# The 64-token stages of a two-layer hybrid transformer on eight cores: unsplit fp32 weights through two column halves of TensorE

### What is the reference?

```python
def rms_norm(x, g, eps=EPS):
    xf = x.astype(jnp.float32)
    y = xf * lax.rsqrt(jnp.mean(xf * xf, axis=-1, keepdims=True) + eps)
    return (y * g.astype(jnp.float32)).astype(x.dtype)

def swiglu(x, w_gate, w_up, w_down):
    return (jax.nn.silu(x @ w_gate) * (x @ w_up)) @ w_down

    for l in range(DEPTH):
        h = h + 0.5 * swiglu(rms_norm(h, ffn1_norm[l]), ffn1_w_gate[l], ffn1_w_up[l], ffn1_w_down[l])
        hn = rms_norm(h, mix_norm[l])
        ...
        else:
            h = h + swa_mixer(hn, swa_w_qkv[o], swa_b_qkv[o], swa_sinks[o], swa_w_out[o], swa_b_out[o],
                              cos_p, sin_p, k_valid)
        h = h + 0.5 * swiglu(rms_norm(h, ffn2_norm[l]), ffn2_w_gate[l], ffn2_w_up[l], ffn2_w_down[l])
    h = rms_norm(h, final_norm)
    return h[:, BLOCK:]
```

### Which lines change?

What it does:

- The 82 units are no longer split. `first_late_unit` is now the first unit of w_sq; `Splits` stops there. TensorE reads the raw buffers directly, and waits for the landing.
- A unit is multiplied in fp32 with 64 stationary columns: the left half of its 1024 columns goes to PSUM partitions 0 to 63, the right half to 64 to 127. Both `moving_rows` and `own_gate_up` do so. `w_gu3` is laid out anew by the host: four feature tiles in a group, in a unit 512 gate and 512 up columns of one 128-row block (the last group has two tiles, so 256 and 256 columns of two blocks). 22 pair tiles become 6.
- `turn_rows` transposes the copied rows, 128 columns at a time: four transposes where eight stacking matmuls stood, and four or two for a group of gate/up. The norm's factor is now one per token, that is per partition of these rows, and ACT applies it in its copy (`scale=rstd[...]`). DVE's `go`, POOL's `po` and `act_own`, and all splits of activations go; DVE multiplies Silu by the PSUM rows straight into `act_own`.
- Column sums of the 64 tokens are doubled to both halves (`own_sums`). After the last two row stages DVE sums the squares over the eight blocks (`own_sum`), and the final norm is one matmul with ones that sums and spreads at once, DVE's mean on 64 columns and POOL's power on 64 columns (`own_rstd`).
- The landing places are 28: h (2), tab, raw_spare, the ring of 9, raw_tails, tails of the split buffers (3), the split buffers themselves (8), xg (3), in this order. A place of a direct unit is free again once TensorE has used it (`used`).

```diff
-RAW_LATE = 10
+N_LATE = 19
+LATE_EARLY, LATE_TAILS, LATE_DOWN, LATE_VALUE = 4, 4, 4, 7
+GROUP = 4
+HALF_ROW = D // 2
...
-    first_late_unit = len(units)
+    first_late_unit = q_tile.units[0]
...
-    late = [ring + i for i in range(RAW_LATE)] + [(at_ring + i) % ring for i in range(ring)]
+    late = [ring + i for i in range(N_LATE)]
+    late[LATE_EARLY:LATE_EARLY] = [(at_ring + i) % ring for i in range(ring)]
...
-                    sp.wait_ge(lo_ready, un["before"] + 1)
+                    sp.wait_ge(used if units[un["before"]]["direct"] else lo_ready, un["before"] + 1)
...
-                if i < 3:
-
-                    sp.wait_ge(used, v_tile.last_unit + 1)
-                elif i < 5:
+                if i < 2:
 
                     sp.wait_ge(xg_lo_ready, KD * 2)
-                elif i < 6:
+                elif i < 3:
 
                     sp.wait_ge(placed, proj.placed)
-                elif i < 9:
+                elif i < LATE_EARLY:
+
+                    sp.wait_ge(pv_done, DH)
+                elif i == LATE_EARLY:
+
+                    sp.wait_ge(lo_ready, k_tile.units[0])
+                elif i < LATE_EARLY + LATE_TAILS + LATE_DOWN:
 
                     sp.wait_ge(used, k_tile.units[0])
                 else:
 
-                    sp.wait_ge(lo_ready, k_tile.units[0])
+                    sp.wait_ge(used, v_tile.last_unit + 1)
...
                 for k, u in enumerate(t.units):
-                    pe.wait_ge(lo_ready, u + 1)
-                    if wait_for is not None:
-                        pe.wait_ge(wait_for[0], wait_for[1] + k + 1)
-                    for n, wt in enumerate((w_hi, w_lo)):
-                        for bank in range(2):
-                            mm = pe.matmul(tiles_ps[t.pair][:, bank, :],
-                                           stationary[:, k, :, :].rearrange("p c n -> p (c n)"),
-                                           wt[u % W_SLOTS][:, bank * 512:(bank + 1) * 512],
-                                           start=k == 0 and n == 0, stop=k == len(t.units) - 1 and n == 1)
+                    pe.wait_ge(landed[units[u]["slot"]], landing[u])
+                    if ready_at and k in ready_at:
+
+                        pe.wait_ge(aux_out, ready_at[k])
+                    for half in range(2):
+                        mm = pe.matmul(tiles_ps[t.pair][half * OWN:(half + 1) * OWN, 0, :], stationary[:, k, :],
+                                       raw_columns(u, half * HALF_ROW, HALF_ROW),
+                                       start=k == 0, stop=k == len(t.units) - 1)
                     mm.then_inc(used, 1)
...
-                for d in range(KD):
-                    mm = pe.matmul(aux_ps[a % 2][:, 0, d * OWN:(d + 1) * OWN], row_raw[:, d * P:(d + 1) * P], stack,
-                                   start=True, stop=True)
+                for i in range(n):
+                    mm = pe.transpose(turned_rows(a, n)[:, :, i, :], rows_in[:, i * P:(i + 1) * P], ident)
                 mm.then_inc(aux_full, 1)
...
+                    n_cols, in_unit = t.n * P, GROUP // t.n
+                    for i, u in enumerate(t.units):
+                        pe.wait_ge(landed[units[u]["slot"]], landing[u])
+                        for j in range(in_unit):
+                            k = i * in_unit + j
...
+                            for half in range(2):
+                                mm = pe.matmul(tiles_ps[t.pair][half * OWN:(half + 1) * OWN, 0, 0:n_cols],
+                                               xg_own[:, k, :], raw_columns(u, (2 * j + half) * n_cols, n_cols),
+                                               start=k == 0, stop=k == KD - 1)
...
-                while self.next < len(units) and self.next - W_SLOTS <= u:
+                while self.next < n_split and self.next - W_SLOTS <= u:
...
+                    act.activation(own_raw[t.o % 2][:, 0:t.n * P], tiles_ps[t.pair][:, 0, 0:t.n * P], ACT.Copy,
+                                   scale=rstd[:, 0:1]).then_inc(tile_out, 1)
...
+                step(dve.tensor_tensor(own_sq[:, :, :], row_h, row_h, ALU.mult))
+                dve.tensor_reduce(own_sum[:, :], own_sq[:, :, :].rearrange("p d n -> p n d"), AX.X, ALU.add
+                                  ).then_inc(squared, 1)
...
+                    dve.wait_ge(silu_ready, st.f0 + n + 1)
+                    dve.tensor_tensor(act_own[:, t.index:t.index + t.n, :], so[n % 2][:, 0:t.n, :],
+                                      turned_rows(a, t.n)[:, 1, :, :], ALU.mult).then_inc(aux_out, 1)
...
+                    elif st.kind == "final":
+                        pool.wait_ge(aux_out, st.stats["a"] + 1)
+                        pool.tensor_tensor(own_rstd[:, :], own_mean[:, :], minus_half.to_broadcast([P, OWN]), ALU.pow
+                                           ).then_inc(rstd_ready, 1)
```

More of the change, by code:

```diff
@@ L921, in own_gate_up @@
                     tile_free(t)
-                    for part, u in enumerate(t.units):
-                        pe.wait_ge(lo_ready, u + 1)
-                        for k in range(KD // 2):
-                            kk = part * KD // 2 + k
-                            if n == 0:
-                                pe.wait_ge(own_lo_ready, KD + kk + 1)
-                            for i, wt in enumerate((w_hi, w_lo)):
-                                mm = pe.matmul(tiles_ps[t.pair][:, 0, 0:2 * P],
-                                               xg_own[:, kk, :, :].rearrange("p c n -> p (c n)"),
-                                               wt[u % W_SLOTS][:, k * 2 * P:(k + 1) * 2 * P],
-                                               start=kk == 0 and i == 0, stop=kk == KD - 1 and i == 1)
-                        mm.then_inc(used, 1)
@@ L942, in own_stats, with final_spread @@
             def own_stats(st):
                 pe.wait_ge(squared, st.stats["squared"])
[L945 removed]
+                pe.wait_ge(aux_out, st.stats["a"] - 1)
+                own_sums(st.stats["a"], own_sum[:, :], 0).then_inc(aux_full, 1)
+            def final_spread(st):
+                pe.wait_ge(squared, st.stats["squared"])
+                pe.wait_ge(aux_out, st.stats["a"] - 1)
+                pe.matmul(aux_ps[st.stats["a"] % 2][:, 0, 0:OWN], ones, own_sum[:, :], start=True, stop=True
+                          ).then_inc(aux_full, 1)
@@ L994, in split_hi @@
                     act.wait_ge(used, u - W_SLOTS + 1)
-                _, raw, hi, _ = shaped(u)
-                act.activation(hi, raw, ACT.Copy).then_inc(hi_ready, 1)
+                act.activation(w_hi[u % W_SLOTS][:, 0:units[u]["width"]], raw_of(u), ACT.Copy).then_inc(hi_ready, 1)
             splits = Splits(split_hi)
@@ new lines, in window_attention, with gate, take @@
+                act.activation(o_own[0:64, :, :], tiles_ps[0][0:64, 0, :].rearrange("p (d n) -> p d n", d=KD), ACT.Copy
+                               ).then_inc(s_out, 1)
+            def own_gate_up(st):
+                def gate(n):
+                    t = st.tiles[n]
+                    a = t.jobs[0]["a"]
+                    act.wait_ge(aux_full, a + 1)
+                    if n >= 2:
+                        act.wait_ge(aux_out, st.tiles[n - 2].jobs[0]["a"] + 1)
+                    act.activation(so[n % 2][:, 0:t.n, :], turned_rows(a, t.n)[:, 0, :, :], ACT.Silu
+                                   ).then_inc(silu_ready, 1)
+                def take(n):
+                    t = st.tiles[n]
@@ L1224, in _ @@
+                for n in range(len(st.tiles)):
+                    take(n)
+                    if n:
+                        gate(n - 1)
+                gate(len(st.tiles) - 1)
             splits.upto(-W_SLOTS)
```

323 lines of the change are left out of this document (141 added, 182 removed).

### What did one profiled run look like?

The page is one execution under the profiler, slowest core; times in us unless marked ns, Lnnn a source line. Parts: engine busy times, 40 slices in busy tenths (PEclk is TensorE's granted clock), DMA queues, the critical chain, the costliest instruction groups (busy, mean ns, idle before and its releaser), DMA issues.

```text
span 1088.5 us, 18451 instructions; the slowest of 8 cores (1084.5 to 1088.5 us)
## 1 busy us (share of the span) xinstructions
PE 1036.1 (95%) x7470; PEld 988.9 (91%) x7470; DVE 701.0 (64%) x977; ACT 503.0 (46%) x843; POOL 218.6 (20%) x203
## 2 busy tenths in 40 slices
PE   5999999999999999998899999999999999868996
PEld 5999999999999999998577899999999999748973
DVE  5544542244444545657655899977698877767995
ACT  5422331232232223213544666665566665647993
POOL 0000000000001330000011354442344442101980
PEclk9999999999999999999999999999999999988999
DMA  9533433233243213213001977885577875599994
GB/s 251 153 97 91 121 100 78 62 95 97 86 126 100 78 59 97 79 30 97 20 22 57 279 242 216 253 270 173 167 232 222 261 262 164 163 300 267 281 294 146
DMA packets 66291, 168.36 MB, mean 155 GB/s; under 512 B 5152, under 2 KB 31776, under 8 KB 66080
## 3 DMA queue, kind: packets, MB, share of 16 engines
q1 hardware_dynamic: 66208, 167.20, 51.2%
HBM read 166.92 MB, written 0.26 MB: 154 GB/s over the span
## 4 chain that ended last, share of the span: by engine, by line
PE 81%; DVE 9%; issue 5%; DMA 2%; ACT 1%; POOL 1%; SPq 0%; POOLq 0%; DVEq 0%; ACTq 0%
PE tile L558 41%; PE tile L566 21%; PE tile L568 10%; DVE w_lo L1278 5%; PE aux L771 1%; PE tile L930 1%; DMA h<-x_t 1%; DMA raw<-w_gu 1%; PE aux L576 1%; PE tile L739 1%; PE aux L586 1%; PE aux L759 1%; ACT w_hi L996 1%; DVE neg_max L1525 0%; PE aux L690 0%
## 5 line engine op out<-in xcount | busy, mean ns | idle before, releaser
L996 ACT ACTIVATE w_hi<-raw 128x1024 fp32r<-128x1024 f32 (+2 forms) x173 | 183.3, 1062 | 357.1 <-PE tile L558 324.2
L558 PE MATMUL tile<-xg,w_hi 128*128 128x264 f32 x1760 | 289.6, 287 | 11.6 <-DVE xg L1288 10.8
L558 PEld LDWEIGHTS tile<-xg,w_hi 128*128 128x128 f32 x1760 | 245.8, 191 | 12.2 <-issue 11.5
L1278 DVE TENSOR_TENSOR w_lo<-raw,w_hi 128x1024 fp32r<-128x1024 f32 (+2 forms) x173 | 220.2, 1274 | 50.7 <-ACT w_hi L996 47.6
L566 PE MATMUL tile<-xg_near,w_hi 128*128 128x416 f32 x720 | 217.1, 367 | 2.6 <-DVE xg_near L1288 2.6
L568 PE MATMUL tile<-xg_near,w_lo 128*128 128x208 f32 x720 | 186.3, 259 | 0.0
L558 PE MATMUL tile<-xg,w_lo 128*128 128x264 f32 x880 | 178.4, 285 | 0.0
L1278 DVE TENSOR_TENSOR w_lo<-raw_more,w_hi 128x1024 fp32r<-128x1024 f32 (+1 forms) x90 | 125.5, 1400 | 21.6 <-ACT w_hi L996 19.3
L566 PEld LDWEIGHTS tile<-xg_near,w_hi 128*128 128x128 f32 x720 | 135.0, 188 | 3.7 <-DVE xg_near L1288 3.1
L568 PEld LDWEIGHTS tile<-xg_near,w_lo 128*128 128x128 f32 x720 | 137.6, 191 | 0.0
L558 PEld LDWEIGHTS tile<-xg,w_lo 128*128 128x128 f32 x880 | 136.7, 190 | 0.0
(11 more groups left out here) (261 smaller groups left out, 1457.6 us busy)
## 6 DMA issues: line engine op xcount, KB each, us to landing
raw<-w_gu SPq DMA_DIRECT2D x92, 512.0 KB, 4.3
raw_more<-w_gu SPq DMA_DIRECT2D x62, 512.0 KB, 4.8
raw<-w_dn SPq DMA_DIRECT2D x31, 704.0 KB, 5.1
raw_more<-w_dn SPq DMA_DIRECT2D x17, 704.0 KB, 5.9
raw<-w_ab SPq DMA_DIRECT2D x17, 512.0 KB, 3.8
raw<-w_abo SPq DMA_DIRECT2D x8, 512.0 KB, 4.2
w_tails<-w_gu SPq DMA_DIRECT2D x7, 512.0 KB, 7.9
raw_late<-w_gu SPq DMA_DIRECT2D x6, 512.0 KB, 11.3
```

Source lines behind the costliest of these rows:

```text
L558: mm = pe.matmul(pair[:, bank, 0:HALF_T], wt, x[:, part, bank * HALF_T:(bank + 1) * HALF_T], start=start and n == 0, stop=stop and n == 2)
L996: act.activation(hi, raw, ACT.Copy).then_inc(hi_ready, 1)
L1278: dve.tensor_tensor(lo, raw, hi, ALU.subtract).then_inc(lo_ready, 1)
```

### How long did it take before?

| | us |
|---|---|
| median of 3 runs | 1091.58 (1091.34 to 1094.36) |
| span of the profiled execution, slowest core (core 4) | 1088.5 |
| spans of the eight cores | 1084.5 to 1088.5 |
| own time of the profiled execution | not recorded apart; the median of the runs is 3.1 above the span |

### What did the forecast say?

Transfers and DVE's split bound the kernel closely, with transfers (the last landing) deciding after the change. Span 1088.5 - 23.8 + 2.7 = 1067.4 us, plus 3.1 from span to median: 1070 us; own range 1057 to 1077 us.

### What happened to the run time?

Run time went down by 1.6%.

| | before | after |
|---|---|---|
| median of the runs, us | 1092.01 (4 runs) | **1074.78** (4 runs, 1074.19 to 1075.64) |
| ratio, with its 95% interval | | 0.984 (0.9825 to 0.9855) |
| span of the profiled execution, slowest core, us | 1088.5 | 1072.7 (core 4) |
| its own time, us | not recorded apart | 1074.5 |
| last matmul of w_dn3 ends, us | 1077.6 | 1054.0 |

What follows compares the result with a forecast made beforehand.

Steps and rivals of the forecast that it cites:

- the last landing decides: Late weight units: transfers at 1.78 us a unit set the end, last landing 1052.9 us, last matmul 1053.8, -23.8 us.
- both ends of 1.61 and 1.84: Bounds for a unit's transfer time, taken as 1.78 us: best 1.61 us, worst 1.84 us.
- Nothing starves: Load queue after 926 us: 28 places free early enough that transfers of units 12 to 81 never pause.
- Side by side: TensorE's units: the matmuls of the two column halves run at once, 0.93 us a unit.
- The 0.09 us of issue: Cost of four instruction issues, added to 0.85 us of matmul to give 0.93 us a unit.
- The rival of one after the other: TensorE's units: the two halves run serially, 1.79 us a unit, 1133 us in all; chance 0.14.
- The rival of uncovered weight loads: TensorE's units: loads never hide behind the other half's matmul, 1.17 us a unit, 1082 us in all; chance 0.12.
- TensorE's own end: TensorE alone, from gate/up at 976.1 us, would end at 1045.4 us, 8 us before the last landing allows.
- the five pieces: Work before gate/up: w_sq waits -1.6, its turn -2.5, attention splits -2.0, output subtraction -0.6, w_swo -3.1; start 9.8 us earlier.
- The clock: If TensorE falls to 1.2 GHz while waiting, a unit takes 1.71 us, under 1.78: at most +0.8 us.
- The end: After the last matmul: +2.7 us in sum, with the power on 64 columns at 5.9 us (+5.0) and the reduction +0.7.
- The lower bound: GpSimd's final power on 64 columns: at least 1.14 us, as a plain 128x64 multiplication, making the end -2.1 us.

Runs made afterwards that it cites:

- experiment 4: Changed kernel, each matmul of the 64-token stages moving 256 instead of 512 columns after a tile's first unit, loads unchanged: 1075.35 us, ratio 0.9842.
- experiment 5: Changed kernel, each of the last 12 units (w_dn3) loading only half its bytes, TensorE multiplying as many columns: 1065.91 us, ratio 0.9759.
- experiment 6: Changed kernel with the four early landing places put behind the ring, so w_sq waits for ring buffers as before: 1082.09 us, ratio 0.9907 to before.
- experiment 7: Changed kernel with 20 landing places instead of 28, the eight split buffers left unused: 1089.34 us, ratio 0.997 to before.
- experiment 8: Kernel before, with its splitting and 19 places, but w_sq loaded first to early late places: 1092.94 us, ratio 1.0004.
- experiment 3: Changed kernel, both halves of a unit sent to the same 64 array columns from each tile's second unit on: 1121.52 us, ratio 1.0265.
- experiment 1: Changed kernel with GpSimd's 64-column power cut into four of 4, 12, 16 and 32 columns: 1076.04 us, one run.

### Why was the prediction right, and where it was not?

*The bound.* Right: the last landing decides (experiments 4 and 5), and the time came from the stretch in which nothing was transferred. The last landing was forecast for 1052.9 us, and the last unit starts at 1052.91. That is closer than the working deserves: the core was 2.7 us early, and a unit took (1052.9 - 925.5) / 70 = 1.82 us, not 1.78 (925.5 is 923.7 + 1.8). The two misses cancel; both ends of 1.61 and 1.84 hold the measured rate. The last matmul ends at 1053.99, forecast 1053.8.

*Nothing starves.* Right for 28 places, as the stretches show. How close that was, the forecast did not say: with 20 places the transfers stand still for 10 us and 14.6 us are lost. The two parts, order (7.3 us) and room (14.6 us), are not a sum. Without the early order the change is still 0.9% faster than before (experiment 6), without the room only 0.3% (experiment 7), and the early order alone, with the split and 19 places, gives nothing (experiment 8). So the order is worth little without the room.

*Matmuls.* Side by side was right, and the size a little high: 0.86 us from one unit to the next, where 0.93 was forecast. The 0.09 us of issue that I carried over from the unit of four fp32r matmuls does not exist here. The rival of one after the other is refuted for the change and built in experiment 3: 1121.5 us where 1133 was worked out. The rival of uncovered weight loads is refuted by the same spacing: 0.86 us leaves no room for a bare load, though each takes at least 0.13 us; in experiment 3, with both halves on the same columns, they hide too, as 1.71 us is twice the 0.853. The rule that a weight load overlaps running matmuls only when it goes to other row groups (the Trainium skill, TensorE: Matmul & The Clock Gate, Part 3: Packing small matmuls) does not hold for these loads of 64 columns, which use the same 128 rows as the matmuls they hide behind; the rule on tiles that load and multiply in parallel (the Trainium skill, TensorEngine Tiling (Array Packing), Key Properties) does, with 0.86 against 1.71 us as its measure.

*TensorE's own end.* Gate/up started at 972.7 us, forecast 976.1; less the 2.7 us of the early core that is 973.4, so the five pieces were sized to 0.7 us in sum. That TensorE alone would have ended 8 us before the last landing allows fits its waits for landings in w_dn3, 9.1 us in the three rows above. The 8.9 us of experiment 5 say less on this: they are what twelve half units give until TensorE bounds those units.

*The clock.* The granted clock did fall, 0.66 from 1035 to 1045 us, and cost nothing; experiment 4 has 0.50 over 30 us at no cost.

*The end.* This is the step that failed, by the size of one term: "0.95 + 63 x 0.078 = 5.9 us". It measured 10.53 us, 4.6 more, and the reduction 1.01 where 0.70 was forecast, 0.3 more. Together the end took 18.7 us, not 13.6. The two rows that the slope was drawn through were both powers, but the one of a single column took 0.95 us, 0.4 us more than the same power right behind it and than the line that all wider ones follow (experiment 1). The lower bound, a plain multiplication, was further off still; neither end of the range for this term held the measured value, and the whole range held the time through the room given to other terms. With the term right, the sum would have been 1075 us, though only since the two misses of the bound cancel.

### What carries over to other kernels?

When a step is moved to more columns, price it by rows of several widths, and look at every row of a form before you draw a line through one of them: here one row of 0.95 us was used where ten of the same trace took 0.54 or 0.55. And look whether the step lies on the path: the change saved a 0.8 us matmul and paid 9.6 us on GpSimd, and undoing that one step gives 1065.5 us. Where a kernel is fed by a queue, look first for the stretch in which nothing is transferred, then count the places: an early start without places for it only moves the pause. And compare an engine with its feed over the whole stretch, not by the unit: at 1.71 us a unit TensorE is still faster than the transfers' 1.82, yet it decided, since in experiment 3 it starts on the last 66 units some 59 us after the transfers have begun to run ahead and has that to catch up; at 0.86 us it did catch up.

### What was unexpected of the hardware?

- GpSimd's power costs 0.157 us a column of 128 partitions beside 0.39 us, so 10.53 us for 64 columns, nine times the plain multiplication of the same shape (1.14 us). A single column takes 0.54 or 0.55 us in ten places of the kernel before, as the line gives, and up to 1.51 us in others; what lengthens it there stays open.
- A DVE reduction of 512 elements to 64 took 1.01 us, the other steps of 512 elements 0.69: it was priced like them.
- Two fp32 matmuls of 64 stationary columns on the two column halves run in the time of one (0.86 against 1.71 us), issued in plain order, with eight cores at work and a granted clock of 1.00.
